# Decoder trunk on one core: mixing and output projection in one block, with the head norm and half of w_out moved into the differential stage

### Which function is being tuned?

```python
def rms_norm(x, g):
    y = x * lax.rsqrt(jnp.mean(x * x, axis=-1, keepdims=True) + LN_EPS) * g
...
for l in range(DEPTH):
    proj = h @ w_in[l]
    ...
    y_sb = _unheads(stick_breaking_attention(...))
    y_diff = differential_attention(...)      # ends with rms_norm per head of 64 columns
    y_conv = short_gated_conv(cb, cc, ch, conv_w[l], valid)
    mix = jnp.concatenate([y_sb, y_diff, y_conv], axis=-1) @ w_out[l]
    h = layer_norm(ALPHA * h + mix, ln1_g[l], ln1_b[l])
    ffn = grouped_moe(h, router_w, router_bias, w_gate[l], w_up[l], w_down[l])
    h = layer_norm(ALPHA * h + ffn, ln2_g[l], ln2_b[l])
```

### What does the change do?

The mixing block goes away. Its norm of `y_df` is made head by head in the differential stage: ScalarE squares and sums one unit's 64 columns, GpSimd makes the root and the two products. The first four row blocks of `w_out` are loaded in that stage too, over the query and key parts of pair 0, which are dead by then. The rest (conv_y back from DRAM, its split, the split of w_out, the transposes) moves into the projection's block, where tile n + 2 is transposed and split after tile n. The low parts of conv_y and of the first four blocks of w_out move from GpSimd to VectorE. The projection uses two pairs of banks instead of three, and loops over tiles are unrolled. Buffers are placed anew: `qk` becomes two buffers, `wv_hi`, `wv_lo`, `sp_hi`, `a_t`, `nrm` and `ln_b` move.

```diff
         y_end = Map(nc, y_at, end)
         y_df = y_end.put("y_df", [P, TILES, 256], F32)
         y_sb = y_end.put("y_sb", [P, TILES, 256], F32)
+        qk1_at = under + 2 * KD * D * 4
+        b = Map(nc, qk1_at, y_at)
+        qk = [b.put(f"qk{i}", [P, 4, TOK], F32R) for i in (1, 0)][::-1]
+        qk0_at, after_qk = b.at - 4 * TOK * 4, b.at
 
 
         t = Map(nc, before_gates, after_gates)
         w_hi = [t.put(f"w_hi{i}", [P, KD, P], F32R) for i in range(2)]
         w_raw = [t.put("w_raw0", [P, KD, P], F32)]
...
-        t = Map(nc, after_wo, y_at)
+        t = Map(nc, after_wo, qk0_at)
         conv_y = t.put("conv_y", [P, CONV_TILES, TOK], F32)
-        wo_raw_at = t.at
-        wo_raw = [t.put(f"wo_raw{i}", [P, D], F32) for i in range(4)]
-        after_wo_raw = t.at
-        sq = t.put("sq", [P, TILES * 4, HD], F32)
-        ms = t.put("ms", [P, TILES * 4], F32)
...
             s_ready, df_link, y_pad, meta_done = sem("s_ready"), sem("df_link"), sem("y_pad"), sem("meta_done")
+            head_squared, head_link, head_normed = sem("head_squared"), sem("head_link"), sem("head_normed")
             m_ready = [sem(f"m_ready{i}") for i in range(2)]
...
                 return range(first + done(k - 1), first + done(k))
+
+            def load_wo(sp_, k):
+                sp_.dma_start(wo_raw[k % 4][:], w_out[L, k * P:(k + 1) * P, :].rearrange("a p n -> p (a n)")) \
+                    .then_inc(wo_loaded[k % 4], 16)
+
+            def wo_high(act, k):
+                act.wait_ge(wo_loaded[k % 4], 16 * (k // 4 + 1))
+                act.activation(wo_hi[:, k, :], wo_raw[k % 4][:], ACT.Copy).then_inc(wo_hi_ready, 1)
+
+            def wo_low(eng, k):
+                eng.wait_ge(wo_hi_ready, k + 1)
+                eng.tensor_tensor(wo_lo[:, k, :], wo_raw[k % 4][:], f32(wo_hi[:, k, :]), ALU.subtract) \
+                    .then_inc(wo_lo_ready, 1)
 
...
+                    sp_.wait_ge(s_ready, U // 2)
+                    for k in range(4):
+                        load_wo(sp_, k)
                     spill_y(CONV_TILES - 1)
...
+                    def head_norm(u):
+
+                        pr, i, hh = UNITS[u]
+                        rows, y0 = tile_rows(i), pr * P + hh * HD
+                        y, ms = y_df[0:rows, i, y0:y0 + HD], head_ms[u % 2][0:rows]
+                        wait_apart(pool, head_squared, u + 1, pool_passed)
+                        pool.tensor_scalar(ms[:, 1:2], ms[:, 0:1], EPS, None, ALU.add).then_inc(head_link, 1)
+                        wait_apart(pool, head_link, 3 * u + 1, pool_passed)
+                        pool.tensor_tensor(ms[:, 2:3], ms[:, 1:2], C["half"][0:rows], ALU.pow).then_inc(head_link, 1)
+                        wait_apart(pool, head_link, 3 * u + 2, pool_passed)
+                        pool.tensor_scalar(y, y, ms[:, 2:3], None, ALU.mult).then_inc(head_link, 1)
+                        wait_apart(pool, head_link, 3 * u + 3, pool_passed)
+                        pool.tensor_tensor(y, y, norm_g[0:rows, :], ALU.mult).then_inc(head_normed, 1)
+
+                    for u in range(U):
+                        head_norm(u)
+                    pool.wait_ge(head_normed, U)
 
...
+                    def head_square(u):
+
+                        pr, i, hh = UNITS[u]
+                        rows, y0 = tile_rows(i), pr * P + hh * HD
+                        act.wait_ge(df_o_taken, u + 1)
+                        if u >= 2:
+                            act.wait_ge(head_normed, u - 1)
+                        act.activation(head_sq[u % 2][0:rows, :], y_df[0:rows, i, y0:y0 + HD], ACT.Square,
+                                       scale=HD ** -0.5, accum_out=head_ms[u % 2][0:rows, 0:1]) \
+                            .then_inc(head_squared, 1)
+
+                    for u in range(U + 4):
                         for g in chunks_due(DF_FILL, u, SB_CHUNKS, 1):
                             conv_take(g)
-                        if u >= 2:
+                        if 2 <= u < U + 2:
                             transposed(u - 2)
                         if u < U:
                             exps(u, 0)
                             exps(u, 1)
+                        if u >= 4:
+                            head_square(u - 4)
 
...
-
-            def load_wo(sp_, k):
-                if k >= 4:
-                    sp_.wait_ge(wo_lo_ready, k - 3)
-                sp_.dma_start(wo_raw[k % 4][:], w_out[L, k * P:(k + 1) * P, :].rearrange("a p n -> p (a n)")) \
-                    .then_inc(wo_loaded[k % 4], 16)
...
-            with nc.Block() as block:
-                @block.sync
-                def _(sp_):
-                    for j in range(CONV_TILES):
-                        sp_.dma_start(conv_y[:, j, :], cy_dram[j]).then_inc(cy_in, 16)
-                    for k in range(KD):
-                        load_wo(sp_, k)
-
-                @block.gpsimd
-                def _(pool):
-                    pool.memset(f32(mix_hi[:, :, TOK:ROWS]), 0.0)
-                    pool.memset(f32(mix_lo[:, :, TOK:ROWS]), 0.0).then_inc(mix_pad, 1)
-                    pool.wait_ge(mix_var, 1)
-                    pool.tensor_tensor(rms[:], ms[:], C["half"].to_broadcast([P, TILES * 4]), ALU.pow) \
-                        .then_inc(mix_rms, 1)
-                    for j in range(CONV_TILES):
-                        pool.wait_ge(conv_hi, j + 1)
-                        pool.tensor_tensor(mix_lo[:, 4 + j, 0:TOK], conv_y[:, j, :], f32(mix_hi[:, 4 + j, 0:TOK]),
-                                           ALU.subtract)
-                    for k in range(WO_LO_AHEAD):
-                        wo_low(pool, k)
-                    pool.wait_ge(mix_pad, 1)
-
-                @block.tensor
-                def _(pe):
-                    pe.wait_ge(mix_normed, 1)
-                    for n in range(TILES):
-                        rows = tile_rows(n)
-                        if n >= 2:
-                            pe.wait_ge(mix_lo_ready, n - 1)
-                        for j in range(4):
-                            src = (y_sb, y_sb, y_df, y_df)[j]
-                            last = pe.transpose(ps[:, n % 2, j * P:j * P + rows],
-                                                src[0:rows, n, (j % 2) * P:(j % 2 + 1) * P], C["ident"][0:rows, 0:rows])
-                        last.then_inc(mix_trans, 1)
-
-                @block.scalar
-                def _(act):
-                    for j in range(CONV_TILES):
-                        act.wait_ge(cy_in, 16 * CONV_TILES)
-                        act.activation(mix_hi[:, 4 + j, 0:TOK], conv_y[:, j, :], ACT.Copy).then_inc(conv_hi, 1)
-                    for k in range(WO_HI_AHEAD):
-                        wo_high(act, k)
-                    for n in range(TILES):
-                        rows = tile_rows(n)
-                        act.wait_ge(mix_trans, n + 1)
-                        act.activation(mix_hi[:, 0:4, n * P:n * P + rows],
-                                       ps[:, n % 2, :].rearrange("p (k t) -> p k t", k=4)[:, :, 0:rows],
-                                       ACT.Copy).then_inc(mix_hi_ready, 1)
-
-                @block.vector
-                def _(dve):
-                    link = Link(dve, mix_link)
-                    link(dve.tensor_tensor(sq[:], y_heads, y_heads, ALU.mult))
-                    link(dve.tensor_reduce(ms[:], sq[:], AX, ALU.add))
-                    dve.tensor_scalar(ms[:], ms[:], 1.0 / HD, EPS, ALU.mult, ALU.add).then_inc(mix_var, 1)
-                    dve.wait_ge(mix_rms, 1)
-                    link(dve.tensor_tensor(y_heads, y_heads, rms[:].unsqueeze(2).to_broadcast([P, TILES * 4, HD]),
-                                           ALU.mult))
-                    dve.tensor_tensor(y_heads, y_heads, norm_g[:].unsqueeze(1).to_broadcast([P, TILES * 4, HD]),
-                                      ALU.mult).then_inc(mix_normed, 1)
-                    for n in range(TILES):
-                        rows = tile_rows(n)
-                        dve.wait_ge(mix_hi_ready, n + 1)
-                        dve.tensor_tensor(mix_lo[:, 0:4, n * P:n * P + rows],
-                                          ps[:, n % 2, :].rearrange("p (k t) -> p k t", k=4)[:, :, 0:rows],
-                                          f32(mix_hi[:, 0:4, n * P:n * P + rows]), ALU.subtract) \
-                            .then_inc(mix_lo_ready, 1)
-
-
             nc.all_engine_barrier()
             clear_stage(stage)
 
+            mix_pad, mix_trans, mix_hi_ready, mix_lo_ready, cy_in, conv_hi, conv_lo = map(sem, (
+                "mix_pad", "mix_trans", "mix_hi_ready", "mix_lo_ready", "cy_in", "conv_hi", "conv_lo"))
             res_in = [sem(f"res_in{i}") for i in range(3)]
             h1_saved = [sem(f"h1_saved{i}") for i in range(3)]
...
                  "rstd_ready", "scaled", "normed", "h1_trans", "h1_taken", "lg_ready", "lg_taken"))
-            T_BANK, LG_BANK = 6, 7
+            MT_BANK, T_BANK, LG_BANK = 4, 6, 7
 
...
```

(208 more changed lines are left out.)

47 lines of the change are left out of this document (12 added, 35 removed).

### What does the profiler show before the change?

How to read it: one execution, slowest core, us unless ns; L and a number is a source line. 1 busy time by engine, 2 the same in 40 slices (tenths; PEclk the granted TensorE clock), 3 DMA queues, 4 the chain that set the end, 5 groups by cost and what they waited for, 6 DMA issues and landing times. The chain is left out here.

```text
span 2316.8 us, 33981 instructions
## 1 busy us (share of the span) xinstructions
PE 1751.1 (76%) x10508; PEld 1506.6 (65%) x10509; DVE 1239.0 (53%) x2320; ACT 817.4 (35%) x1674; POOL 585.9 (25%) x540
## 2 busy tenths in 40 slices
PE   4999999989459926885249999999893897188822
PEld 4898888878447715774147888877782775177711
DVE  2135765636432265873931456667464423767758
ACT  2125675424120022662111266754342101146511
POOL 2241101000131142542751501110005111434445
PEclk8999999969778957998569999999796897599965
DMA  7551022100531136874636511120003211288654
GB/s 235 194 203 47 19 84 83 37 28 19 187 118 65 41 100 194 287 263 180 214 114 203 192 39 37 67 100 20 28 20 119 91 55 58 84 276 280 217 203 169
DMA packets 181417, 287.73 MB, mean 124 GB/s; under 512 B 13920, under 2 KB 128608, under 8 KB 181104
## 3 DMA queue, kind: packets, MB, share of 16 engines
q1 hardware_dynamic: 152400, 181.00, 23.9%
q10 hardware_dynamic: 16208, 58.86, 6.7%
q0 software_dynamic: 12672, 46.14, 6.0%
HBM read 205.55 MB, written 91.95 MB: 128 GB/s over the span
## 5 line engine op out<-in xcount | busy, mean ns | idle before, releaser
L810 PE MATMUL ps<-act_hi,cw_lo 128*128 128x346 f32 (+1 forms) x576 | 196.6, 341 | 0.0
L816 PE MATMUL ps<-act_hi,cw_hi 128*128 128x346 f32 (+1 forms) x576 | 189.7, 329 | 0.0
L813 PE MATMUL ps<-act_lo,cw_hi 128*128 128x346 f32 (+1 forms) x576 | 189.2, 328 | 0.0
L2142 PE MATMUL ps<-cst,nrm 128*128 128x128 f32 x144 | 35.3, 426 | 166.1 <-POOL nrm L2117 166.1
L238 PE MATMUL ps<-act_hi,w_lo 128*128 128x346 f32 (+1 forms) x384 | 127.7, 332 | 39.5 <-POOL w_lo L708 36.1
L1327 DVE TENSOR_REDUCE df_stat<-ps 16x1 f32<-16x16 f32 (+8 forms) x144 | 100.8, 700 | 86.3 <-PE ps L929 86.1
L1167 DVE TENSOR_TENSOR cw_lo<-c_raw,cw_hi 128x1024 fp32r<-128x1024 f32 x24 | 43.9, 1831 | 183.1 <-ACT cw_hi L1029 183.1
L2142 PEld LDWEIGHTS ps<-cst,nrm 128*128 128x128 f32 x144 | 28.2, 223 | 173.3 <-issue 173.3
L1121 ACT ACTIVATE prob<-ps,df_stat 16x16 f32<-16x16 f32 (+8 forms) x144 | 100.1, 696 | 99.2 <-DVE df_stat L1331 98.9
L246 PE MATMUL ps<-qk 64*128 64x512 f32 (+15 forms) x1080 | 131.6, 353 | 3.9 <-issue 3.4
L238 PE MATMUL ps<-gu_hi,xt_lo 128*128 x416 | 123.5, 297 | 11.0 <-issue 5.4
(11 more groups left out here) (263 smaller groups left out, 4750.9 us busy)
## 6 DMA issues: line engine op xcount, KB each, us to landing
y_slots<-y_out ACTq DMA_DIRECT2D x52, 512.0 KB, 3.4
res<-h_rows SPq DMA_DIRECT2D x36, 512.0 KB, 5.2
e_raw<-in_w_gate_dram SPq DMA_DIRECT2D x32, 512.0 KB, 4.5
e_raw<-in_w_up_dram SPq DMA_DIRECT2D x32, 512.0 KB, 5.9
e_raw<-in_w_down_dram SPq DMA_DIRECT2D x32, 512.0 KB, 5.8
h_rows<-nrm ACTq DMA_DIRECT2D x28, 512.0 KB, 2.6
w_raw<-in_w_in_dram SPq DMA_DIRECT2D x24, 512.0 KB, 5.6
c_raw<-in_w_in_dram SPq DMA_DIRECT2D x24, 512.0 KB, 4.4
```

The source lines that it names most:

```text
L810: pe.matmul(ps[:, bank, 0:c1 - c0], cw_lo[c % 2][:, k, :], act_hi[:, k, c0:c1], start=k == 0, stop=False)
L813: pe.matmul(ps[:, bank, 0:c1 - c0], cw_hi[c % 2][:, k, :], act_lo[:, k, c0:c1], start=False, stop=False)
L816: last = pe.matmul(ps[:, bank, 0:c1 - c0], cw_hi[c % 2][:, k, :], act_hi[:, k, c0:c1], start=False, stop=k == KD - 1)
L2142: last = pe.transpose(ps[:, 2 * r + j, k * P:(k + 1) * P], nrm[r][:, kk * P:(kk + 1) * P], C["ident"])
```

### How long did it take before?

| | |
|---|---|
| time, median of 3 | 2326.64 us (2325.54 to 2326.84) |
| profiled execution | 2318.39 us, span 2316.8 us |
| TensorE matmul busy | 1751.1 us, 76% |
| VectorE busy | 1239.0 us, 53% |
| ScalarE busy | 817.4 us, 35% |
| GpSimd busy | 585.9 us, 25% |
| mean DMA rate | 124 GB/s |

### Did it help?

Run time went down by 1.5%.

| | |
|---|---|
| before | 2326.09 us median (4 runs) |
| after | 2288.69 us median (2286.13 to 2292.83, 4 runs) |
| ratio | 0.9845, 95% interval 0.9824 to 0.9865: 31 to 41 us less |
| profiled execution after | 2290.82 us, span 2288.5 us |

What follows compares the result with a forecast made beforehand. TensorE's standstill before the projection was taken as the bound, with conv_y ending last: 21 + 24 = 45 us saved over two layers after moved transposes, less 5 us drag, net 40 us, giving 2287 us, range 2272 to 2304.

Steps and rivals of the forecast that it cites:

- 5 us of drag in the differential stage: Differential stage: ScalarE's added squares and GpSimd working beside VectorE cost 0.07 us in each of 72 units, 5 us.
- What stood in series before: Before the first projection matmul: norm of y_df, conv_y from DRAM, w_out's load and split, transposes and a barrier run serially.
- What ends last after the change is conv_y: Before the projection: conv_y lands last, at 636.4 us in layer 0 and 1763.9 plus 4 us in layer 1.
- The time until the projection can run: Projection start: last piece about 11 us behind conv_y, 4.8 us of matmuls already done; 25.6 and 28.5 us earlier.
- What is given back in the projection: Inside the projection: seven tiles' transposes move in, two overlapping rows of 0.44 us each, about 4.5 us a layer.
- The way to slower: Differential stage: square or GpSimd work lengthens each of 72 units by 0.7 us, 50 us lost, 2332 us; slower 0.03.

### Why was the prediction right, and which of its terms were off?

The prediction was 2287 us (2272 to 2304), and the kernel took 2288.69 us, 0.9845 of the time before (0.9824 to 0.9865). Its argument was a sum over one stretch: the projection starts once conv_y has landed and been split, 54 us earlier over both layers, less 9 us for transposes that move into it, less 5 us of drag in the differential stage: 40 us. The medians differ by 37.4 us, and the changed stretches by 41.6.

The main cause of the gain is that the preparation of the projection no longer stands in series behind conv_y's landing. Before, 31.9 us (layer 0) and 38.9 us (layer 1) passed between the first work on conv_y (636.37 and 1763.88) and the first projection matmul (668.23 and 1802.78). In that time GpSimd made eight low parts one after the other (18.7 us in layer 0). The load of w_out's fifth block waited for its buffer, and so for the first of the four low parts of w_out; ScalarE stood 9.1 us at that block's high part; and the transposed tiles, ready long before, stood behind it in ScalarE's queue. These are the rows of the kernel before in layer 0:

```profile
623.07 2.56 DVE L1454 TENSOR_TENSOR y_df<-y_df,norm_g 128x2304 f32<-128x2304 f32 x1
...
637.51 9.42 POOL L1412 TENSOR_TENSOR mix_lo<-conv_y,mix_hi 128x1040 fp32r<-128x1040 f32 x4 [17.07 <-ACT mix_hi L1435]
646.89 9.24 POOL L1390 TENSOR_TENSOR wo_lo<-wo_raw,wo_hi 128x1024 fp32r<-128x1024 f32 x4
...
653.24 1.06 ACT L1386 ACTIVATE wo_hi<-wo_raw 128x1024 fp32r<-128x1024 f32 x1 [9.13 <-DMA wo_raw<-in_w_out_dram]
655.83 1.06 ACT L1386 ACTIVATE wo_hi<-wo_raw 128x1024 fp32r<-128x1024 f32 x1 [1.54 <-DMA wo_raw<-in_w_out_dram]
656.79 1.06 ACT L1441 ACTIVATE mix_hi<-ps 128x512 fp32r<-128x512 f32 x2
```

Afterwards the fifth of the eight row blocks of w_out, the first that needs conv_y, starts for the first tile 7.6 us after the first work on conv_y in both layers, with four row blocks already done. The stretch from the differential stage's last matmul to the routing's first fell from 268.5 to 247.6 us in layer 0 and from 255.0 to 234.3 us in layer 1, 41.6 us together.

- *What stood in series before: the norm of y_df, conv_y, w_out, the transposes, the barrier.* Right but for the norm. In layer 0 it ended at 625.6 us, 10.7 us ahead of the first work on conv_y; in layer 1 it ended at 1777.3 us, 14.5 us before ScalarE took the first transposed tile (1791.8). The forecast did not name ScalarE's order, which held the tiles.
- *What ends last after the change is conv_y.* Right in layer 0, and shown: with the 7 MB copy that stands ahead of conv_y on its queue issued early, conv_y was ready 16.5 us after the differential stage's last matmul instead of 29.6, and the stretch fell by another 13.4 us (247.6 to 234.2), while layer 1, which has no such copy, stayed at 234 us. The whole kernel then took 0.9778 of the time before (0.9755 to 0.9801). In layer 1 the same 7.6 us lie between conv_y and the fifth row block, but no run moved conv_y alone there. Seven profiles with conv_y issued at 609 to 616 us had it ready 30.4 to 31.2 us after the copy's issue, wherever its own issue stood. The Trainium skill, "DMA: Bandwidth & Descriptors", section "Two DMAs through the same engine are not ordered", says that within one queue of one DMA engine descriptors start in order; the trace agrees with that.
- *The time until the projection can run.* Forecast 25.6 and 28.5 us earlier: the first tile's last piece 11 us behind conv_y, less 4.8 us for the 21 matmuls done by then. Counted to the start of the 21st matmul it was 26.4 and 27.5 us (674.25 and 648.54 us in layer 0, 1809.75 and 1772.40 in layer 1), and that matmul started 11.2 us behind conv_y in both layers. Two errors hide in this. The matmuls took 6.0 and 7.0 us before instead of 4.8, as part of them ran at the low clock, so more was saved. In layer 1 conv_y was put 4 us later for the head norms on GpSimd and came 7.2 us later (16.6 instead of 9.4 us behind the differential stage's last matmul). From that matmul to the next block's first instruction 8.3 us passed (1744.60 to 1752.93 us) instead of 1.7 (1754.50 to 1756.20), because GpSimd needs about 2.1 us for one head norm and had more than three left. In layer 0 this costs nothing, as conv_y comes later anyway.
- *What is given back in the projection.* Forecast 4.5 us a layer for seven tiles' transposes; behind the 21st matmul 5.5 and 6.7 us came back. The transposes were near the forecast: with all nine tiles transposed ahead of the projection, the seven tiles took about 4 us less. The forecast left out the clock. The rest of the first tile, from its fifth row block on, took 8.2 us before at a granted clock of 1.00, and 11.6 and 11.1 us afterwards at 0.73 and 0.76, behind the wait for conv_y. That part is read from the trace, not isolated. The change from three pairs of banks to two added no wait: from the fifth row block to the projection's end TensorE was idle 10.2 us in both kernels, each time ahead of the layer's routing work.
- *5 us of drag in the differential stage.* None was seen. From the stage's first reduction on VectorE to its last matmul, layer 0 took 218.9 us before and 219.1 us after at the same granted clock of 0.88, though ScalarE's busy time rose from 86.3 to 94.6 us and GpSimd's from 0 to 56.4. In layer 1 it took 217.1 instead of 212.9 us at 0.89 instead of 0.94. But the kernel before with only ScalarE's order changed, with no norm in the stage, took 218.9 us there at 0.88; and at a clock of 0.91 the stage took 215.8 us with the norm put back behind it and 215.7 and 215.8 us in two runs with the norm in it. The stage follows the granted clock, not the norm.
- *The way to slower* was 0.7 us more for each of 72 units. It did not happen, by the same rows.

So the mechanism was right in the main, and the nearness of the number is in part luck: 3 us too little was charged behind the wait and 5 us too much in the differential stage, and how fast the untouched stages ran differed by more than either from one profiled execution to the next.

What each part is worth was not forecast, and it is not what the change's parts suggest. Taking one part out of the finished kernel, measured in the two stretches together: putting the norm back on VectorE at once cost 2.9 us, though it takes 17 us, because it fits into the wait for conv_y in layer 0 (minus 2.9) and only 5.8 us of it count in layer 1. Loading all of w_out behind conv_y cost 9.9 us. Putting the low parts back on GpSimd cost 9.9 us. Transposing all tiles first gained 6.8 us, all in layer 0. The largest single piece was none of these: in the kernel before, letting ScalarE make only four high parts of w_out instead of six ahead of the tiles saved 10.3 + 9.6 us (the whole kernel 0.9917, 0.9885 to 0.9949), half of what the whole change gave. The block boundary that the change removes (4.8 us of idle time of TensorE at its entry in that run, part of it a wait for GpSimd) was not tried alone. These pieces are taken from two ends, one added to the kernel before and the others removed from the kernel after, so their sum says nothing.

The part with GpSimd missed its own expectation (1 to 6 us). VectorE and GpSimd, both subtracting fp32 tiles from SBUF, held each other up: VectorE's 1.2 us became 3.2 us at the median. The Trainium skill, "SBUF — State Buffer", section "SBUF: two separate sides", says that VectorE with two SBUF inputs and a GpSimd instruction that reads SBUF take one port pair as an exclusive lock for a whole instruction. The trace agrees: 1.2 + 2.4 = 3.6 us is near the longest of VectorE's, 3.42 us.

### What carries over to other kernels?

When an engine waits ahead of a phase, find the transfer that lands last and price only what stands in series behind it. Work that fits beside the transfer costs nothing there: with the long wait of layer 0 that held for a 17 us norm and for nine transposes, and spreading the transposes over the busy projection instead cost 5.4 us. In layer 1, with its shorter wait, it held only in part. Look in each in-order queue for an instruction whose input comes late and that stands ahead of ready work; here moving two copies of ScalarE behind nine small ones, alone in the kernel before, gave half of the gain. Look too at what is queued ahead of the transfer: a copy of 7 MB that nobody needs soon held conv_y up by 13 us.

### What did the runs show of the hardware beyond that?

- VectorE and GpSimd on fp32 subtractions with two SBUF inputs: 1.2 and 2.4 us alone, 3.2 and 2.9 us at the median in the stretch where they run together, and 3.4 us each where both are held up, so that GpSimd's help gained nothing while it ran. The kernel before shows it too, in layer 1, where the norm's two products overlap GpSimd's lows of conv_y: 4.74 and 4.62 us instead of 2.56, and 14.0 us for GpSimd's four instead of 9.4.

```profile
1767.87 4.74 DVE L1452 TENSOR_TENSOR y_df<-y_df,rms 128x2304 f32<-128x2304 f32 x1 [6.26 <-POOL rms L1408]
1772.64 4.62 DVE L1454 TENSOR_TENSOR y_df<-y_df,norm_g 128x2304 f32<-128x2304 f32 x1
```

- A head norm on GpSimd costs far more than its elements: four operations on one or 64 columns took 1.6 us of busy time and 2.1 us from one unit to the next (0.2, 0.57, 0.46 and 0.32 us, with about 0.2 us between them), as these rows of the kernel after show.

```profile
606.17 0.22 POOL L776 TENSOR_SCALAR head_ms<-head_ms 128x1 f32<-128x1 f32 x1
606.58 0.57 POOL L778 TENSOR_TENSOR head_ms<-head_ms,cst 128x1 f32<-128x1 f32 x1 [0.18 <-POOL head_ms L776]
607.35 0.46 POOL L780 TENSOR_SCALAR y_df<-y_df,head_ms 128x64 f32<-128x64 f32 x1 [0.21 <-POOL head_ms L778]
607.99 0.32 POOL L782 TENSOR_TENSOR y_df<-y_df,norm_g 128x64 f32<-128x64 f32 x1 [0.18 <-POOL y_df L780]
```
